# One raw load of W_out ahead of four of FFN 2, mask products behind the scores, FFN 2's input from the new residual

## What was changed

Three things. (1) The load of unit U_OUT + 5 is issued in front of the wait for `go_done` and of four loads of FFN 2's part of the ring; it was issued behind them. (2) In an item of the selected or window branch the bf16 mask products stand behind the fp32 score products of both parts of the item, where they stood behind each part's. (3) Two full-width DVE products after item 2 (residual times gain, and the two gains joined) go away; after W_out, DVE makes the new residual first, half by half, and each half of FFN 2's input as a product of that half with the gain. The residual's own two products and the two gained ones that fed it, which stood behind FFN 2's input, are gone from there.

```diff
--- before.py
+++ after.py
@@ -1242,11 +1242,12 @@
         sp.wait_ge(own_exp, 2)
         sp.dma_start(p_raw[:, :, :], A["pt"]).then_inc(p_loaded, 16)
         sp_load(sp, U_OUT + 4)
+        sp_load(sp, U_OUT + 5)
 
         sp.wait_ge(go_done, 1)
         for u in range(RAW_MORE + RAWS, RAW_MORE + RAWS + 4):
             sp_load(sp, u)
-        for u in range(U_OUT + 5, RAW_MORE + RAWS):
+        for u in range(U_OUT + 6, RAW_MORE + RAWS):
             sp_load(sp, u)
 
         sp.wait_ge(s_ready, len(ITEMS) - 1)
@@ -1523,14 +1524,6 @@
                 dve.wait_ge(masks_made, 13)
                 dve.tensor_tensor(at_sb[:, :].rearrange("p (h n) -> p h n", h=HEADS), PS[:, 4, :].rearrange("p (h n) -> p h n", h=HEADS),
                                   gla_causal[:, :].unsqueeze(1).to_broadcast([P, HEADS, P]), ALU.mult).then_inc(a_masked, 1)
-            if it == 2:
-                dve.wait_ge(gains_loaded, 16)
-                dve.wait_ge(qz_ready, 5)
-                dve.wait_ge(v_act, owner_rank(V_AT["h", 0]))
-                dve.wait_ge(v_dve, owner_rank(V_AT["h", 1]))
-                dve.tensor_tensor(u_tok[:, :], h_tok[:, :], early_gains[:, 2, :], ALU.mult).then_inc(gains_joined, 1)
-                dve.wait_ge(gains_joined, 1)
-                dve.tensor_tensor(early_gains[:, 2, :], early_gains[:, 1, :], early_gains[:, 2, :], ALU.mult).then_inc(gains_joined, 1)
             if 4 <= it < 8:
                 dve_rest(dve, U_OUT + 1 + it - 4)
             for n in TURN_AFTER.get(it, ()):
@@ -1562,21 +1555,21 @@
 
         for u in range(U_OUT + SLOTS + 2, U_OUT + KC + SLOTS - 2):
             dve_rest(dve, u)
-
-        dve.wait_ge(gains_joined, 2)
-        gained(sig, early_gains[:, 2, :], 0, 1)
+        dve.wait_ge(gains_loaded, 16)
+        gained(t_tok, early_gains[:, 1, :], 0, 1)
         join_squares(MIX_NORM, 2)
-        gained(sig, early_gains[:, 2, :], 1, 2)
+        gained(t_tok, early_gains[:, 1, :], 1, 2)
         scale = tok_reciprocal(MIX_NORM)
+        dve.wait_ge(v_act, owner_rank(V_AT["h", 0]))
+        dve.wait_ge(v_dve, owner_rank(V_AT["h", 1]))
         dve.wait_ge(tok_scaled, 2)
         for b in range(2):
             cols = slice(b * HALF, (b + 1) * HALF)
-            dve.scalar_tensor_tensor(u_tok[:, cols], sig[:, cols], scale, u_tok[:, cols], ALU.mult, ALU.add).then_inc(u_tok_ready, 1)
-        for b in range(2):
-            gained(t_tok, early_gains[:, 1, :], b, 2)
+            dve.scalar_tensor_tensor(h_tok[:, cols], t_tok[:, cols], scale, h_tok[:, cols], ALU.mult, ALU.add).then_inc(tok_h, 1)
+            dve.wait_ge(tok_h, b + 1)
+            dve.tensor_tensor(u_tok[:, cols], h_tok[:, cols], early_gains[:, 2, :][:, cols], ALU.mult).then_inc(u_tok_ready, 1)
         for i in range(2, 6):
             lo_set(i)
-        residual(scale, 4)
         for u in range(U_OUT + KC + SLOTS - 2, U_OUT + KC + SLOTS):
             dve_rest(dve, u)
         tok_reciprocal(PRE_NORM)
@@ -1603,7 +1596,7 @@
         gained(t_tok, late_gains[:, 0, :], 0, 4)
         join_squares(FFN2_NORM, 5)
         gained(t_tok, late_gains[:, 0, :], 1, 5)
-        residual(tok_reciprocal(FFN2_NORM), 6)
+        residual(tok_reciprocal(FFN2_NORM), 4)
         for i in range(6, 10):
             lo_set(i)
         for u in range(U_GATE + SLOTS - 2, U_END):
@@ -1623,7 +1616,7 @@
             dve.tensor_tensor(t_tok[:, cols], u_tok[:, cols], late_gains[:, 1, cols], ALU.mult).then_inc(tok_scaled, 1)
             if x == 1:
                 join_squares(PLE_NORM, 5 + x + 1, x)
-        residual(tok_reciprocal(PLE_NORM), 6 + len(GATE_PARTS))
+        residual(tok_reciprocal(PLE_NORM), 4 + len(GATE_PARTS))
 
     def pe_late(pe_):
         def scores(it):
@@ -1642,20 +1635,19 @@
                                     skip_group_check=True)
             else:
                 keys, t0, w = ((ks_hi, ks_lo), 0, SEQ) if b == SLC else ((kw_hi, kw_lo), WT0, WINW)
-                for c0 in range(0, w, HALF):
-                    c1 = min(w, c0 + HALF)
-                    n = (c1 - c0) // P
-                    first = t0 + c0 // P
+                parts = [(c0, min(w, c0 + HALF)) for c0 in range(0, w, HALF)]
+                for c0, c1 in parts:
                     for s, (a, k) in enumerate(passes([x[:, hd * P:(hd + 1) * P] for x in (q_hi, q_lo)], [x[:, c0:c1] for x in keys])):
                         pe_.matmul(to[:, c0:c1], a, k, start=(s == 0), stop=(s == 2))
 
-                    mm = pe_.matmul(to[:, c0:c1].rearrange("p (a b) -> p a b", a=n), neg_tileb[:, :],
-                                    identb[0:NT, first:first + n].unsqueeze(2).to_broadcast([NT, n, P]), start=False, stop=True,
-                                    skip_group_check=True)
-                    if b == WIN and c0 == 0:
-                        mm = pe_.matmul(to[:, 0:P], identb[:, :], neg_past[:, :], start=False, stop=True, skip_group_check=True)
-                    if c1 == w:
-                        mm = pe_.matmul(to[:, w - P:w], identb[:, :], neg_future[:, :], start=False, stop=True, skip_group_check=True)
+                for c0, c1 in parts:
+                    n, first = (c1 - c0) // P, t0 + c0 // P
+                    pe_.matmul(to[:, c0:c1].rearrange("p (a b) -> p a b", a=n), neg_tileb[:, :],
+                               identb[0:NT, first:first + n].unsqueeze(2).to_broadcast([NT, n, P]), start=False, stop=True,
+                               skip_group_check=True)
+                if b == WIN:
+                    pe_.matmul(to[:, 0:P], identb[:, :], neg_past[:, :], start=False, stop=True, skip_group_check=True)
+                mm = pe_.matmul(to[:, w - P:w], identb[:, :], neg_future[:, :], start=False, stop=True, skip_group_check=True)
             mm.then_inc(s_ready, 1)
 
         def turn(n):
```

## The computation

```python
# attention, per head: scores of the selected and of the window branch, masked, softmax
s_s = where(m_s, q @ kg.T, NEG);  p_s = softmax(s_s)
s_w = where(m_w, q @ kw.T, NEG);  p_w = softmax(s_w)
...
mix = concatenate([o_nsa, o_gla], axis=-1) @ w_out
h = h + rmsnorm(mix, mix_post_g)
f = swiglu(rmsnorm(h, ffn2_pre_g), ffn2_w_gate, ffn2_w_up, ffn2_w_down)
h = h + 0.5 * rmsnorm(f, ffn2_post_g)
```

## The kernel as it stood

| | us |
|---|---|
| median of 3 runs (lowest, highest) | 1047.43 (1045.51, 1048.89) |
| the profiled execution | 1045.87 |
| its span, slowest core (fastest) | 1044.0 (1038.6) |
| PE busy | 1024.8 (98%) |
| DVE busy | 733.1 (70%) |
| ACT busy | 428.1 (41%) |
| granted clock of TensorE, by core | 0.996 to 0.999 |
| w_raw load of 512 KB, issue to landing, median of 112 | 4.2 |
| w_more load of 512 KB, issue to landing, median of 60 | 10.5 |
| share of the chain of waits: PE, DVE, DMA, ACT | 86%, 6%, 4%, 2% |

### One profiled run, no edit

One profiled execution on the slowest core, in us unless ns is written; L12 is line 12 of the kernel. 1 busy time (PEld: TensorE's weight loads), 2 busy tenths in 40 slices (PEclk: granted clock), 3 DMA queues, 4 the chain that ended last, 5 costly groups with the idle time before them and its releaser, 6 DMA issues.

```text
span 1044.0 us, 12956 instructions; the slowest of 8 cores (1038.6 to 1044.0 us)
## 1 busy us (share of the span) xinstructions
PE 1024.8 (98%) x4872; PEld 848.8 (81%) x4872; DVE 733.1 (70%) x1119; ACT 428.1 (41%) x689; POOL 6.3 (1%) x26
## 2 busy tenths in 40 slices
PE   8999999999999999999999999999999999899997
PEld 6888888888888888888888888887898877878886
DVE  5996766758586666757576676799543646599996
ACT  6763223231322323231322323464233455488885
POOL 1000000000000000000000000000000000000000
PEclk9999999999999999999999999999999999999999
DMA  8112111111111112111111211700573133599992
GB/s 252 53 41 81 43 58 61 41 62 40 61 61 41 61 41 81 40 43 61 57 45 56 66 41 57 246 1 4 163 220 125 40 86 116 194 319 330 325 336 93
DMA packets 32509, 108.15 MB, mean 104 GB/s; under 512 B 3592, under 2 KB 4416, under 8 KB 32192
## 3 DMA queue, kind: packets, MB, share of 16 engines
q1 hardware_dynamic: 32208, 107.23, 31.7%
q10 hardware_dynamic: 144, 0.05, 0.0%
q0 software_dynamic: 96, 0.05, 0.0%
HBM read 106.79 MB, written 0.52 MB: 103 GB/s over the span
## 4 chain that ended last, share of the span: by engine, by line
PE 86%; DVE 6%; DMA 4%; ACT 2%; issue 1%; SPq 0%; DVEq 0%; ACTq 0%
PE PS L879 36%; PE PS L901 23%; PE PS L2422 7%; PE PS L1705 6%; PE PS L2393 2%; PE PS L2371 2%; DMA w_more<-in_weights 2%; DMA w_raw<-in_weights 1%; PE PS L849 1%; DMA x_first<-in_xt 1%; PE PS L2449 1%; PE PS L1851 1%; PE PS L1686 1%; DVE wb L539 1%; PE PS L1650 1%
## 5 line engine op out<-in xcount | busy, mean ns | idle before, releaser
L879 PE MATMUL PS<-x_op,r_hi 128*128 128x512 f32 x1120 | 344.8, 389 | 0.0
L879 PEld LDWEIGHTS PS<-x_op,r_hi 128*128 128x128 f32 x1120 | 210.2, 188 | 43.7
L879 PE MATMUL PS<-x_op,r_lo 128*128 128x512 f32 x560 | 217.8, 389 | 0.0
L901 PE MATMUL PS<-h_hi,r_hi 128*128 128x512 f32 x352 | 137.5, 391 | 0.0
L901 PE MATMUL PS<-h_lo,r_hi 128*128 128x512 f32 x352 | 137.0, 389 | 0.0
L901 PE MATMUL PS<-h_hi,r_lo 128*128 128x512 f32 x352 | 137.0, 389 | 0.0
L1007 DVE TENSOR_TENSOR fT<-fT,PS 128x512 f32<-128x512 f32 x160 | 106.0, 684 | 36.3 <-PE PS L901 36.3
L879 PEld LDWEIGHTS PS<-x_op,r_lo 128*128 128x128 f32 x560 | 105.1, 188 | 21.8
L579 ACT ACTIVATE r_hi<-w_raw 128x512 fp32r<-128x512 f32 x108 | 67.0, 623 | 102.7 <-PE PS L901 87.5
L579 ACT ACTIVATE r_hi<-s_raw 128x512 fp32r<-128x512 f32 x80 | 49.3, 627 | 91.4 <-DVE s_raw L634 33.5
L901 PEld LDWEIGHTS PS<-h_hi,r_hi 128*128 128x128 f32 x352 | 66.1, 188 | 14.0 <-DVE fT L1007 0.4
(11 more groups left out here) (355 smaller groups left out, 1592.5 us busy)
## 6 DMA issues: line engine op xcount, KB each, us to landing
w_raw<-in_weights SPq DMA_DIRECT2D x112, 512.0 KB, 4.2
w_more<-in_weights SPq DMA_DIRECT2D x60, 512.0 KB, 10.5
xT<-in_xt SPq DMA_DIRECT2D x2, 2048.0 KB, 14.0
x_first<-in_xt SPq DMA_DIRECT2D x7, 512.0 KB, 13.7
w_a<-in_cmp_w SPq DMA_DIRECT2D x4, 512.0 KB, 6.0
w_b<-in_cmp_w SPq DMA_DIRECT2D x4, 512.0 KB, 5.4
early_gains<-in_early_gains SPq DMA_DIRECT2D x1, 1536.0 KB, 11.1
late_gains<-in_late_gains SPq DMA_DIRECT2D x1, 1024.0 KB, 11.6
```

What stands on the lines that cost most here:

```text
L879: mm = pe_.matmul(PS[:, bank, :], a, b, start=(OPENS[i] and j == 0 and s == 0), stop=(j == PAIRED - 1 and s == 2), skip_group_check=True)
L901: mm = pe_.matmul(PS[:, ring[r % 4], :], a, b, start=(c == 0 and s == 0), stop=(c == 1 and s == 2))
```

## Measured

About level: a run takes 0.48% less time than it did.

The changed kernel took 1041.3 us as a median of 20 runs, against 1047.4 us for the kernel before: 6.1 us less by the medians. The ratio is 0.9952 (95% interval 0.9936 to 0.9969), that is 5.0 us less; it leaves out the three executions held back most by a lower clock (1073 to 1157 us) but keeps two at 1052 and 1053 us.

What follows compares the result with a forecast made beforehand. TensorE was taken to set the pace from the score items to the start of FFN 2. The terms 3.0 + 1.0 + 0.4 = 4.4 us took 1047.4 to 1043.0 us, range 1040.8 to 1046.2 us.

Steps and rivals of the forecast that it cites:

- the load order: Before the last item's exponential: U_OUT + 5 lands near 887 us, ACT's wait goes and TensorE gets 3.0 us back.
- the mask order: Score items ahead of the linear attention's output: one fp32-to-bf16 change less per item, 0.2 us each over five, 1.0 us.
- FFN 2's input: At the start of FFN 2: weight splitting starts earlier and a 0.64 us TensorE gap closes, 0.4 us gained.
- The DVE products taken out after item 2: After item 2: the 2.4 us of DVE work taken out free no wait of TensorE.
- The rival, that the load stream sets the end: Through FFN 2: four delayed loads push the end back, time stays at 1047.5 us; within 0.3% given 0.23.

## Afterwards

### Why the prediction was right, and which terms missed

The forecast was 4.4 us less (1043.0 us); measured were 5.0 us less by the ratio and 6.1 us less by the medians (1041.3 us). The direction and the main mechanism were right; the three terms of the sum, 3.0 us for the load order, 1.0 us for the mask order and 0.4 us for FFN 2's input, each missed in size.

- **The load order is the largest single part of the gain, as forecast.** The forecast took 3.0 us, the idle time of TensorE on core 3. With this part of the change alone, the slowest core of the quieter die (cores 4 to 7; cores 0 and 1 ran at a lower clock there) took 3.8 us less on one chip (1054.2 against 1058.0 us) and 4.2 us less on another (1051.0 against 1055.2 us), and the stretch from the compressed scores to the last product with values was 18.1 us on nearly every core. Before, it was 19.0 to 23.6 us. The mechanism was the one named: one raw unit, issued behind four loads that nobody wanted yet, held up ACT's rounding, the exponential behind that in ACT's order, the copy behind that, and TensorE. Behind the four loads it was rounded 9.7 us after its issue (882.86 to 892.61 us on core 3); ahead of them it was there when ACT asked, within about 5 us of its issue.
- **The term was too small, because the gap costs more than its length.** The cores that set the time had 23.0 and 23.6 us in that stretch, 4.9 and 5.5 us above 18.1, with 2.96 and 3.58 us of idle time. Behind the gap their granted clock fell (0.50 in the two microseconds from 898 us on core 3). When twelve filling products were put into the gap, with the load as late as before, the clock stayed at 1.00 and the stretch was 21.3 us at the same wait of ACT (4.41 us, against 4.38 us and 23.0 us without them). So the low clock was worth about 1.7 us on the cores that had it, two of eight, which the forecast left out although the windows of the kernel before show it.
- **The mask order was sized at 1.0 us, and is worth 1.8 us.** The forecast took 0.2 us for each of five items. A selected item fell from 2.46 to 2.17 us and a window item from 1.92 to 1.66 us (starts of the first product to the next stage's first); up to the linear attention's output that is 1.5 us, and 0.3 us more behind it. With the mask order alone the mean of the quieter die's four cores fell by 1.6 us (0.7 to 2.6). Their slowest took 1057.7 against 1058.0 us in five runs, in which the longest wait for the load, up to 6.00 us, still fell on one core or another; how much of the 1.8 us the slowest core gets without the new load order stays open.
- **FFN 2's input was sized at 0.4 us; no gain of the whole time is shown for it.** The gap of 0.64 us ahead of the second unit closed, and the first turn of the hidden row came 0.8 us earlier behind the filling products (12.6 against 13.4 us). On core 3 a lead of 0.7 us held up to the last turn, and was then given back: ACT waited 0.53 and 0.48 us for the last units' loads, and TensorE 0.55 us for a low part behind them; the stretch from the filling products to the first gate product stayed at 101.3 us. On core 5, where ACT waited for no load, it fell from 101.3 to 100.6 us. Where FFN 2 ran at a granted clock of 0.81 the same part took about 0.7 us from this stretch; that TensorE then asks for its units later is a likely reason, not a tested one. With this part alone the mean of the quieter die's cores stayed where it was (0.7 us either way).
- **The DVE products taken out after item 2 freed nothing, as forecast.** With FFN 2's input changed alone, these products gone, the score items took the 22.0 and 8.7 us of before.
- **The rival, that the load stream sets the end,** held only for the last 0.7 us, on core 3. The gain in front of FFN 2 was kept: FFN 2 began 6.4 us earlier there, and its loads came 6.4 us earlier with it (the four loads issued some 14 us ahead of it went out from 903.97 us, where it was 910.39 us).

The main cause of the measured gain is the load order: 3.8 and 4.2 us on the slowest core where it was tried alone. The mask order adds 1.8 us on every core. On the mean of the eight cores the two add up. The stretch from the compressed scores to the last product with values fell from 20.7 to 18.1 us, 2.6 us, and with the load order alone the mean of the quieter die fell by 2.2 and 2.6 us. With the 1.8 us that makes 4.4 us, of the 4.8 us by which the mean core's span fell, from 1041.3 us in the profiled execution before to 1036.5 us over the 15 executions of the changed kernel below 1045 us.

That the total came near the forecast is in part luck. On core 3, from which the terms were read, the stages fell by 1.8 and 4.9 us, 6.7 us against the 4.4 us forecast. The slowest core gained less than that, since another core is the slowest now: in the 15 executions below 1045 us it was never core 3. And by the slowest core the size of each part isn't settled: with everything but the load order the slowest core of the quieter die took 3.6 us less on a chip where the load order alone gave 4.2 us, and the whole change was not timed on that chip.

### What to carry to other kernels

Follow a wait through the order of the engine that sits on it: a load wanted by a side task held up TensorE only because an exponential stood behind that task, and moving one issue ahead of four undid it. Read such a wait on all cores, not on one, since the two slowest cores were the ones on which it was longest (4.38 and 5.01 us of ACT, against 2.06 us on another), and look at the granted clock behind each gap of TensorE before pricing the gap by its length. Small gains inside a stage that streams its weights last only as long as the stream is ahead; look at the last units, not at the first. And set the mean of the cores beside the slowest: the mask order's 1.6 us stood in the mean and not in the slowest core.

### What the runs showed of the hardware

- TensorE's granted clock fell to its lower level (0.50, 1.2 GHz) behind idle times of 2.96 and 3.58 us on the two slowest cores of the kernel before, and not behind 2.25 us on core 6. In the changed kernel with the old load order it stayed at 1.00 on core 4 behind an idle time of 3.27 us, where the stretch from the compressed scores to the last product with values was 21.7 us, close to 18.1 and that wait, and fell to 0.50 on core 0 behind one of 1.85 us. The length of the gap alone doesn't decide.
- During FFN 2 some executions ran at a granted clock of about 0.81: on cores 0 and 1 of the changed kernel's profiled execution, and on all cores of the two chips of the experiments. The stretch from the filling products ahead of FFN 2 to the embedding's first gate product was then 109 to 113 us instead of 101.3 us. Core 1 of the changed kernel, one window (time, busy time of TensorE with instructions, of its weight loads, DVE, ACT and GpSimd, granted clock, DMA share, GB/s):

```profile
945.00:965.00 20.00, 20.00 (x80) 16.58 (x79) 17.05 (x17) 14.53 (x17) 0.00 (x0) 0.81 1.01 340
```

  The Trainium skill, page "TensorE: Matmul & The Clock Gate", section "Seeing it yourself", names a peak-current limiter that takes a die to 13/16 of the clock, 81.2%; the trace agrees in the value. It differs in the reach: core 3, on the same die, had a mean granted clock of 0.999 in that execution. In most of the 20 executions that gave the 5.0 us all cores had 0.995 or more over the whole kernel, so the state isn't always there.
- Behind fp32 products of 512 columns each step to a bf16 weight load left 0.36 us between weight loads, against under 0.1 us between fp32 loads; behind products of 128 columns the step left under 0.1 us. Putting a selected item's two steps together saved 0.29 us.
